# Forgetting attention: the decay moved from the exponential's bias into scaled copies of V, and one exponential for two heads

**Profiler page.** How to read it: one execution, slowest core, us unless ns; L and a number is a source line. 1 busy time by engine, 2 the same in 40 slices (tenths; PEclk the granted TensorE clock), 3 DMA queues, 4 the chain that set the end, 5 groups by cost and what they waited for, 6 DMA issues and landing times.

```text
span 4810.7 us, 58654 instructions; the slowest of 8 cores (4791.3 to 4810.7 us)
## 1 busy us (share of the span) xinstructions
PE 3878.8 (81%) x19373; PEld 1752.5 (36%) x19373; DVE 2019.0 (42%) x3068; ACT 1719.4 (36%) x3547; POOL 254.7 (5%) x347
## 2 busy tenths in 40 slices
PE   3576668776996999999765666777779979999997
PEld 2333323332443444444333333333324434444443
DVE  4433334444446333333564333344535453333345
ACT  3255556665212211211333445566641221111113
POOL 0100000000111000000001000000001100000000
PEclk9788886666997999999777878866669979999997
DMA  3200000001342321320302000000023412312203
GB/s 88 20 1 7 7 7 7 7 1 19 30 42 25 49 31 23 53 31 14 46 8 21 7 7 1 7 7 7 1 26 37 35 31 36 44 27 36 44 5 101
DMA packets 230979, 120.31 MB, mean 25 GB/s; under 512 B 139024, under 2 KB 215072, under 8 KB 230688
## 3 DMA queue, kind: packets, MB, share of 16 engines
q0 software_dynamic: 220768, 95.81, 16.5%
q1 hardware_dynamic: 9920, 20.75, 1.3%
HBM read 203.96 MB, written 8.39 MB: 44 GB/s over the span
## 4 chain that ended last, share of the span: by engine, by line
PE 62%; ACT 15%; DVE 10%; issue 9%; DMA 3%; ACTq 0%; DVEq 0%; POOL 0%; SPq 0%; POOLq 0%
PE PSa L852 10%; PE PSa L855 9%; PE PSa L865 9%; PE PSa L752 7%; ACT PR L651 6%; PE PSa L539 4%; PE PSa L755 3%; PE PSa L666 3%; PE PSa L845 3%; PE PSa L894 2%; PE PSa L773 2%; PE PSa L668 2%; PE PSa L542 2%; PE PSa L631 2%; DVE sm L569 2%
## 5 line engine op out<-in xcount | busy, mean ns | idle before, releaser
L852 PE MATMUL PSa<-hT,wsl 128*128 128x512 bf16 x2048 | 488.0, 381 | 16.0 <-DMA wsl<-moe_w_up 16.0
L651 ACT ACTIVATE PR<-PSa,biasu 128x256 bf16<-128x256 f32 (+1 forms) x1152 | 469.4, 459 | 77.3 <-PE PSa L631 28.4
L855 PE MATMUL PSa<-hT,wsl 128*128 128x512 bf16 x2048 | 484.2, 379 | 0.0
L858 DVE TENSOR_TENSOR TFa<-TFa,PSa 128x512 f32<-128x512 f32 x256 | 176.2, 688 | 680.2 <-PE PSa L855 666.9
L865 PE MATMUL PSa<-yT 128*128 128x512 bf16 x2048 | 443.3, 379 | 0.0
L752 PE MATMUL PSa<-hT,wsl 128*128 128x512 bf16 x1536 | 369.9, 384 | 62.4 <-DMA wsl<-w_branch 62.4
L674 PE MATMUL PSa<-PR,R 128*128 128x512 bf16 (+3 forms) x640 | 331.1, 532 | 100.8 <-ACT PR L651 50.6
L655 DVE TENSOR_TENSOR PR<-PR,tri_b 128x128 bf16<-128x128 bf16 x512 | 113.6, 225 | 589.6 <-ACT PR L651 295.3
L539 PE MATMUL PSa<-wsl,hT 128*128 128x256 bf16 x2048 | 330.8, 315 | 19.7 <-DMA wsl<-w_in 11.8
L642 ACT ACTIVATE PR<-PSa 128x512 bf16<-128x512 f32 (+3 forms) x640 | 303.2, 535 | 119.5 <-PE PSa L631 116.8
L847 ACT COPY TFa<-PSa 128x512 f32<-128x512 f32 x128 | 74.9, 585 | 707.2 <-PE PSa L845 362.2
(11 more groups left out here) (210 smaller groups left out, 4384.6 us busy)
## 6 DMA issues: line engine op xcount, KB each, us to landing
wsl<-w_in POOLq DMA_DIRECT2D x96, 256.0 KB, 5.0
wsl<-moe_w_gate POOLq DMA_DIRECT2D x32, 512.0 KB, 6.0
wsl<-moe_w_up POOLq DMA_DIRECT2D x32, 512.0 KB, 7.8
yT<-moe_w_down POOLq DMA_DIRECT2D x32, 512.0 KB, 9.4
x_sb<-x SPq DMA_DIRECT2D x4, 2048.0 KB, 22.8
out<-x_sb SPq DMA_DIRECT2D x4, 2048.0 KB, 7.2
wsl<-w_branch POOLq DMA_DIRECT2D x48, 128.0 KB, 4.6
PR<-w_out POOLq DMA_DIRECT2D x4, 1024.0 KB, 8.2
```

The costliest lines, as they stand in the source:

```text
L651: A("act", lambda e, a=a, pi=pi, lo=lo, hi=hi, c0=c0, kb=kb, qb2=qb2, sbk=sbk: e.activation(PR[:, pi, lo - c0:hi - c0], pb[sbk[a]][:, lo - ...
L852: A("pe", lambda e, k=k, q=q, fc=fc, bg=bg, wv=wv: e.matmul(pb[bg], wv[:, k, fc * 128:(fc + 1) * 128], hT[:, k, qsl(q)], start=(k == 0), s ...
L855: A("pe", lambda e, k=k, q=q, fc=fc, bu=bu, wv=wv: e.matmul(pb[bu], wv[:, k, 256 + fc * 128:256 + (fc + 1) * 128], hT[:, k, qsl(q)], start ...
```

**Old kernel.**

| what | value |
|---|---|
| time, median of 2 runs | 4818.97 us (4814.99 to 4822.95) |
| the profiled execution: time, span | 4812.32 us, 4810.7 us |
| busy, share of the span | PE 81%, DVE 42%, ACT 36%, POOL 5% |
| chain that ended last | PE 62%, ACT 15%, DVE 10%, issue 9% |
| L651 exponentials (forgetting units) | x1152, 469.4 us busy, 6% of the chain |
| L674 V matmuls (forgetting units) | x640, 331.1 us busy |
| L655 masks | x512, 113.6 us busy, mean 225 ns |
| one forgetting unit, layer 0: first exponential starts, last one ends | 758.54 us, 826.79 us |

**Task.**

```python
def forgetting_attention(q, k, v, logf):
    scale = dh ** -0.5
    F = jnp.cumsum(logf, axis=-1)
    for q0 in range(0, S, Q_BLOCK):
        kend = q0 + Q_BLOCK
        mask = jnp.arange(kend)[None, :] <= jnp.arange(q0, kend)[:, None]
        s = jnp.einsum('bhqd,bhkd->bhqk', q[:, :, q0:kend], k[:, :, :kend]).astype(jnp.float32) * scale
        s = s + (F[:, :, q0:kend, None] - F[:, :, None, :kend])
        a = _masked_softmax(s, mask)
        outs.append(jnp.einsum('bhqk,bhkd->bhqd', a.astype(v.dtype), v[:, :, :kend]))
```

**Modification.** The biases of a unit are clamped at zero and put through one exponential. Per step, one exponential without bias covers both heads (2 x 512 columns over two PSUM banks), one mask operation covers both heads, and up to four VectorE operations write V times the decay into one of four buffers of 4 x 128 columns, which lie in the two TB tiles. Each V matmul of 512 columns becomes two of 256 columns with their own weights.

```diff
                 if is_fox:                       # head of each unit, after biasu is formed
+                    A("dve", lambda e: e.tensor_scalar(biasu[:, :, :, 0:8], biasu[:, :, :, 0:8], 0.0, None, ALU.min), r=["biasu"], w=["biasu"])
+                    A("act", lambda e: e.activation(biasu[:, :, :, 0:8], biasu[:, :, :, 0:8], AF.Exp), r=["biasu"], w=["biasu"])
...
+                VSkeys = [("VS", r) for r in range(4)]
+                def VSv(r):                      # four buffers of 4 x 128 columns in TB[0], TB[1]
+                    return TB[r // 2][:, (r % 2) * 512:(r % 2 + 1) * 512].rearrange("p (x c) -> p x c", x=4)
...
                 def emit_E(q, kb):
...
-                        else:
-                            for s2 in range(2):
...
-                                A("act", lambda e, ...: e.activation(PR[:, pi, lo - c0:hi - c0], pb[sbk[a]][:, lo - c0:hi - c0], AF.Exp,
-                                                                     bias=biasu[:, a, kb, qb2:qb2 + 1], scale=0.125), ...)
-                        if jd >= 0:
-                            A("dve", lambda e, pi=pi: e.tensor_tensor(PR[:, pi, 0:128], PR[:, pi, 0:128], tri_b[:], ALU.mult), r=[("PR", pi), "tri_b"], w=[("PR", pi)])
...
+                    A("act", lambda e, pp=pp, sb0=sb0, N=N: e.activation(PR[:, 2 * pp:2 * pp + 2, 0:N], PSa[:, sb0:sb0 + 2, 0:N], AF.Exp, scale=0.125),
+                      r=[("pb", sb0), ("pb", sb0 + 1)], w=[("PR", 2 * pp), ("PR", 2 * pp + 1)])
+                    if jd >= 0:
+                        A("dve", lambda e, pp=pp: e.tensor_tensor(PR[:, 2 * pp:2 * pp + 2, 0:128], PR[:, 2 * pp:2 * pp + 2, 0:128],
+                                                                  tri_b[:].unsqueeze(1).to_broadcast([128, 2, 128]), ALU.mult), ...)
+                    r_ = vs_ctr[0] % 4
+                    vs_ctr[0] += 1
+                    vs = VSv(r_)
+                    for a in range(2):
+                        for s2 in range(2):
+                            lo = max(c0, s2 * 256)
+                            hi = (s2 + 1) * 256
+                            if lo >= hi:
+                                continue
+                            qb2 = 2 * q + s2
+                            A("dve", lambda e, ...: e.tensor_scalar(vs[:, a * 2 + s2, :], Vu[:, kb, a * 128:(a + 1) * 128], biasu[:, a, kb, qb2:qb2 + 1], None, ALU.mult),
+                              r=[("Vu", kb), "biasu"], w=[("VS", r_)])
+                    return prs + [r_]
...
                 def emit_AV(q, kb, prs):         # forgetting branch
...
-                            A("pe", lambda e, ...: e.matmul(pb[ob][:, c0:512], Vu[:, kb, a * 128:(a + 1) * 128], PR[:, pi, 0:N], start=(kb == 0), stop=(kb == nkb - 1)),
-                              r=[("PR", pi), ("Vu", kb)], w=[("pb", ob)])
+                            for s2 in range(2):
...
+                                A("pe", lambda e, ...: e.matmul(pb[ob][:, lo:hi], vs[:, a * 2 + s2, :], PR[:, pi, lo - c0:hi - c0], start=(kb == 0 and s2 == 0), stop=(kb == nkb - 1)),
+                                  r=[("PR", pi), ("VS", r_)], w=[("pb", ob)])
...
+                if is_fox:
+                    fence([("TB", 0), ("TB", 1)], VSkeys)      # before the unit's attention; the reverse after it
```

More of the change, by code:

```diff
@@ L632, in emit_S @@
                           r=[("QK", kb)] + qk_keys, w=[("pb", sbk[a])])
+                VSkeys = [("VS", r) for r in range(4)]
+                vs_ctr = [0]
+                def VSv(r):
+                    return TB[r // 2][:, (r % 2) * 512:(r % 2 + 1) * 512].rearrange("p (x c) -> p x c", x=4)
                 def emit_E(q, kb):
                     jd, c0, N = geom(q, kb)
[L636 to L641, removed]
+                    sb0 = (kb % 2) * 2
+                    sbk = [sb0, sb0 + 1]
+                    pp = next_pr() // 2
+                    next_pr()
+                    prs = [2 * pp, 2 * pp + 1]
+                    if not is_fox:
+                        for a in range(2):
+                            pi = prs[a]
@@ L654, in emit_E @@
-                        if jd >= 0:
-                            A("dve", lambda e, pi=pi: e.tensor_tensor(PR[:, pi, 0:128], PR[:, pi, 0:128], tri_b[:], ALU.mult), r=[("PR", pi), "tri_b"], w=[("PR", pi)])
-                    return prs
+                            if jd >= 0:
+                                A("dve", lambda e, pi=pi: e.tensor_tensor(PR[:, pi, 0:128], PR[:, pi, 0:128], tri_b[:], ALU.mult), r=[("PR", pi), "tri_b"], w=[("PR", pi)])
+                        return prs
+                    A("act", lambda e, pp=pp, sb0=sb0, N=N: e.activation(PR[:, 2 * pp:2 * pp + 2, 0:N], PSa[:, sb0:sb0 + 2, 0:N], AF.Exp, scale=0.125),
+                      r=[("pb", sb0), ("pb", sb0 + 1)], w=[("PR", 2 * pp), ("PR", 2 * pp + 1)])
@@ new lines, in emit_E @@
+                    if jd >= 0:
+                        A("dve", lambda e, pp=pp: e.tensor_tensor(PR[:, 2 * pp:2 * pp + 2, 0:128], PR[:, 2 * pp:2 * pp + 2, 0:128],
+                                                                  tri_b[:].unsqueeze(1).to_broadcast([128, 2, 128]), ALU.mult),
+                          r=[("PR", 2 * pp), ("PR", 2 * pp + 1), "tri_b"], w=[("PR", 2 * pp), ("PR", 2 * pp + 1)])
+                    r_ = vs_ctr[0] % 4
+                    vs_ctr[0] += 1
+                    vs = VSv(r_)
@@ new lines, in emit_E @@
+                    for a in range(2):
+                        for s2 in range(2):
[4 more added lines that the diff above has]
+                            qb2 = 2 * q + s2
+                            A("dve", lambda e, a=a, s2=s2, kb=kb, qb2=qb2, vs=vs: e.tensor_scalar(vs[:, a * 2 + s2, :], Vu[:, kb, a * 128:(a + 1) * 128], biasu[:, a, kb, qb2:qb2 + 1], None, ALU.mult),
+                              r=[("Vu", kb), "biasu"], w=[("VS", r_)])
@@ L670, in emit_AV @@
                     else:
+                        r_ = prs[2]
+                        vs = VSv(r_)
                         for a in range(2):
@@ L673, in emit_AV @@
                             pi = prs[a]
-                            A("pe", lambda e, a=a, ob=ob, pi=pi, kb=kb, c0=c0, N=N, nkb=nkb: e.matmul(pb[ob][:, c0:512], Vu[:, kb, a * 128:(a + 1) * 128], PR[:, pi, 0:N], start=(kb == 0), stop=(kb == nkb - 1)),
-                              r=[("PR", pi), ("Vu", kb)], w=[("pb", ob)])
+                            for s2 in range(2):
+                                lo = max(c0, s2 * 256)
+                                hi = (s2 + 1) * 256
+                                if lo >= hi:
+                                    continue
+                                A("pe", lambda e, a=a, s2=s2, ob=ob, pi=pi, kb=kb, c0=c0, lo=lo, hi=hi, nkb=nkb, vs=vs: e.matmul(pb[ob][:, lo:hi], vs[:, a * 2 + s2, :], PR[:, pi, lo - c0:hi - c0], start=(kb == 0 and s2 == 0), stop=(kb == nkb - 1)),
+                                  r=[("PR", pi), ("VS", r_)], w=[("pb", ob)])
                 def emit_post_a(q):
@@ L731, in build_program @@
                 emit_post_b(pend_a, 0)
+                if is_fox:
+                    fence(VSkeys, [("TB", 0), ("TB", 1)])
             fence(K_UNIT, K_M4)
```

**Effect.** Run time went up by 3.0%.

The changed kernel took 4965.87 us (median of 11 runs; 4821.18 us before, beside it): 1.0301 times the time before, 95% interval 1.0288 to 1.0313, so slower by 3%, about 145 us.

The account below looks back on a forecast made before the run. ScalarE's exponentials bound a full step before, TensorE was the next limit; +19.5 us of stops less 11 us saved gave +8.5 us a unit, taken as +6, so eight units add 48 us: 4867 us, range 4790 to 4945.

Parts of the forecast that it names:

- the sum of what is added: Per forgetting unit: stops add 19.5 us, the diagonal zero; less 11 us saved in full steps, +8.5 us.
- The full steps: 24 full steps of each forgetting unit: 1.35 us a step, saving 0.47 us each, 11 us a unit.
- The stops: TensorE waits for the second step's scaled V behind the division: some 6.5 us, three times a unit, 19.5 us.
- The deduction: In full steps VectorE can run ahead, so +6 us a unit was taken instead of +8.5 us.
- The diagonal: Diagonal steps: scaling after the mask adds 0.6 to 0.9 us to the chain, eating the merged exponential's gain: zero.
- The other side: Denser matmuls lift the clock towards 2.4 GHz, full steps fall to 1.05 us: 4787 us; faster by over 2% 0.09.

**Why the prediction was wrong.**

The prediction was 4867 us with a range of 4790 to 4945 us, a little slower; the kernel took 4966 us. The direction and the mechanism, TensorE stopping for a scaled V behind the division, were right. The step that failed is the sum of what is added: a stop was put at 6.5 us and took 8.2 us (40 us in all), the diagonal was put at zero and cost 3.5 us a unit (28 us), the head of a unit was left out and cost 2.7 us (22 us), and 2.5 us a unit were taken off for VectorE running ahead, which it cannot do (20 us). The full steps gained 1.4 us a unit more than forecast, 11 us. Together that is the 99 us between forecast and measurement.

**The main cause.** A unit is the attention of two forgetting heads: four blocks of 512 queries, each a chain of steps of 128 keys, 24 full steps and 16 on the diagonal. VectorE closes each block of queries with a division, 8.2 us of which two reciprocals are 6.7 us. The change put an operation behind it, in the same engine's order, that TensorE cannot do without: the scaled V of the block's second step. TensorE stood idle 8.05 us in front of the matmul that needs it where the timeline was read, and 24 such waits, three in each of eight units, add up to 190 us in the trace of the slowest core. In the pace of the steps a stop costs 8.2 us, 24.5 us a unit. Three changes show it: without the reciprocals the changed kernel took 0.9909 of the time before instead of 1.0301, about 190 us less, while the kernel before gained only 12 us without them; and with the same operations in another order, three steps' scaled V made ahead, it took 4883 us in two executions.

**The full steps: right.** The prediction put a full step at 1.35 us, by adding up the loop of two steps at TensorE's low clock, and the gain at 0.47 us from a step of about 1.8 us before (13.09 us for 29 exponentials, in which shorter ones of the diagonal are counted; a full step took 1.86 us). Without the stops it averaged 1.34 us: 12.4 us a unit gained, 11 forecast. The average hides two levels, so that it met the forecast so closely is in part luck: a step was 1.45 to 1.55 us right after a stop, where the granted clock was 0.50 (1.2 GHz), and 1.1 to 1.2 us later in the long blocks, where it had risen to 1.00 (2.4 GHz).

**The stops: seen, but each mis-sized.** The prediction gave 6.5 us for a stop; it was 8.2 us. It credited 2.3 us until the second step's V would be needed anyway and took four scalings as 0.8 us. In the timeline 1.6 us passed from the first of these scalings to the V matmul (820.72 to 822.30); four scalings alone are 1.25 us, 0.31 us from one to the next (14 in 4.35 us). And the V was wanted only 1.85 us after the division began, as the first step's scalings run ahead of the division: it starts 1.0 us after the start of the last block's final matmuls, against 0.4 us before. That is 5 us a unit, 40 us in all.

**The deduction: no ground for it.** The sum stood at +8.5 us a unit, and +6 was taken "as VectorE can run ahead in full steps". Nothing in the order lets it help: at a change of block the division follows the first step's scaling directly, so the second step's scaled V cannot be made early, however idle VectorE was before. Only when the order itself was changed did a unit get 9.8 us shorter, 5 of them in the idle stretches.

**The diagonal: zero forecast, +3.5 us.** The two effects were named rightly, the merged exponential shortening the chain and the scaling behind the mask lengthening it; they do not cancel. From the starts of the exponentials, the 16 diagonal steps took 23.6 us before, 19.9 us with the merged exponential and the unscaled V, and 27.0 us with the scaled V but without the division: 3.7 us given and 7.1 us taken. The 24 full steps took 29.2 and 36.2 us in those two kernels, so the scaled V costs 14 us a unit beside the stops, half of it on the diagonal (49.1 us a unit against 63.1). What of this is the scaling and what the split into matmuls of 256 columns was not measured apart.

**Between units: left out, +2.7 us.** The clamp and the exponential of the biases, with the fences, stand at the head of the next unit behind the last division, ahead of ScalarE's first work there; 22 us over eight units. ScalarE stands idle 11.2 us until the clamp is done and it can form the exponential of the biases, and the next unit's first activation, in order behind it, starts 11.6 us after the last exponential of the steps instead of 8.5 us. The kernel with the merged exponential alone has the same 2.6 us. Which of the operations costs it was only read from the timeline, not tested.

**The other side.** The prediction's way to a faster kernel, a rising clock, came half true: the granted clock of a unit went from 0.50 to 0.60 here, and to 0.80 with the merged exponential alone, where the kernel took 4680.9 us. The stops are not what kept it away: without the division, with TensorE's wait of 8.05 us down to 1.3 us, the clock of the unit was still only 0.64. In the kernel's time it is the scaled V, with its stops and its narrower matmuls, that makes the difference between 4681 and 4966 us. The halves do not add: alone, the merged exponential took 19.1 us off a unit and the scaling put 29.9 us on, together 10.8 us; both at once put on 15.5 us (4680.9 and 5073.7 us against 4817 us before, and 4966 us with both).

**What to carry to other kernels.**

Before putting a small operation on an engine that looks idle, find the longest block of work in that engine's program order and ask which new operation stands behind it and who waits for that: here VectorE, busy 42% of the time, held 32 blocks of 8.2 us, and leaving out most of each had gained only 12 us in all, because nothing urgent followed them. Price the block as a whole stop of the consumer, once per occurrence, and take nothing off for free time elsewhere unless the order lets the operation move there. Where the operation does not depend on the block, emit it ahead as far as buffers allow, or break up the block.

**What the runs showed of the hardware that was not expected.**

The granted clock stayed at 0.50, TensorE's low level of 1.2 GHz, through all 68 us of the old unit, although the profile shows TensorE busy for 56.95 of 68.25 us. It rose to 1.00 (2.4 GHz) in full steps of 1.1 us with the merged exponential, where it was busy 6.46 of 8 us. So the busy share was the higher one at the low clock, 83% against 81%; matmuls take longer there (four V matmuls of 256 columns took 1.01 us at 0.50 and 0.60 us at 1.00). In the second kernel the steps came faster, 1.1 us instead of 1.86 us; what raised the clock was not tested.

A reciprocal of 64x512 from PSUM took 3.35 us on VectorE, five times a multiplication of the same shape (0.68 us). A scaling of 128x128 in bf16 took 0.25 us and came every 0.31 us, so 1152 of them, small as they are, kept VectorE busy for 276.7 us. A mask of 128x256 took 0.29 us against 0.225 us for 128x128: twice the columns, 1.3 times the time. The Trainium skill ("VectorE: DVE Perf Modes", section "The TRN2 errata — SBUF-src ops pay a fixed extra latency per instruction") says that every operation with a source in SBUF pays a fixed cost, which many small ones pay again and again. The trace agrees with that in kind. In size it is above the page: with the page's measured fixed term of about 150 cycles and four elements a cycle at 0.96 GHz a scaling of 128 columns would be an estimated 0.19 us, and 0.25 us was measured.
